# Output units in two sets of banks by turns, and the last output tile of each norm made token half by token half

**Trace summary.** How to read it: one execution, slowest core, us unless ns; L and a number is a source line. 1 busy time by engine, 2 the same in 40 slices (tenths; PEclk the granted TensorE clock), 3 DMA queues, 4 the chain that set the end, 5 groups by cost and what they waited for, 6 DMA issues and landing times.

```text
span 2466.0 us, 45016 instructions
## 1 busy us (share of the span) xinstructions
PE 2378.3 (96%) x19391; PEld 2248.4 (91%) x19391; DVE 1006.9 (41%) x1240; ACT 805.6 (33%) x1021; POOL 72.0 (3%) x147
## 2 busy tenths in 40 slices
PE   8999998999999999999998999998998988999997
PEld 8999998898988989999998999998886578999997
DVE  3232335355454753333335233335114675333244
ACT  3322224445445342222224222214112644222222
POOL 1000000101111000000000000000000000000000
PEclk9999999999999999999999999999999999999999
DMA  5522223445455322222222222222797922222221
GB/s 174 123 87 100 79 93 110 159 177 201 148 196 173 103 69 103 85 96 87 83 94 84 87 85 102 78 95 83 274 348 284 399 104 73 98 85 91 92 89 53
DMA packets 62307, 317.21 MB, mean 129 GB/s; under 512 B 7691, under 2 KB 7739, under 8 KB 40675
## 3 DMA queue, kind: packets, MB, share of 16 engines
q1 hardware_dynamic: 46226, 260.13, 29.2%
q0 software_dynamic: 15952, 55.22, 7.0%
HBM read 287.37 MB, written 27.95 MB: 128 GB/s over the span
## 4 chain that ended last, share of the span: by engine, by line
PE 87%; DVE 4%; DMA 3%; ACT 2%; issue 1%; SPq 1%; POOL 0%; ACTq 0%; DVEq 0%; POOLq 0%
PE PS L618 71%; PE PS L595 7%; DMA WR<-w_in 2%; PE PS L772 1%; PE PS L779 1%; PE PS L885 1%; DMA KPG<-cache_kt 1%; PE PS L897 1%; PE PS L874 1%; DVE X L1341 1%; PE PS L719 1%; DVE XL L1353 1%; DVE X L1347 1%; PE PS L817 1%; PE PS L697 1%
## 5 line engine op out<-in xcount | busy, mean ns | idle before, releaser
L618 PE MATMUL PS<-XH,WH 128*128 128x260 f32 x3776 | 766.2, 284 | 4.9 <-ACT SG L972 2.2
L618 PE MATMUL PS<-XH,WL 128*128 128x260 f32 x3776 | 760.8, 283 | 0.0
L618 PE MATMUL PS<-XL,WH 128*128 128x260 f32 x3776 | 759.4, 283 | 0.0
L1279 DVE TENSOR_TENSOR WL<-WR,WH 128x2048 fp32r<-128x2048 f32 x184 | 421.6, 2291 | 814.6 <-ACT WH L949 811.1
L618 PEld LDWEIGHTS PS<-XH,WH 128*128 128x128 f32 x3776 | 582.5, 188 | 16.3 <-issue 14.7
L618 PEld LDWEIGHTS PS<-XH,WL 128*128 128x128 f32 x3776 | 581.9, 188 | 0.0
L618 PEld LDWEIGHTS PS<-XL,WH 128*128 128x128 f32 x3776 | 580.5, 188 | 0.0
L949 ACT ACTIVATE WH<-WR 128x2048 fp32r<-128x2048 f32 x179 | 341.8, 1910 | 443.2 <-PE PS L618 315.5
L618 PE MATMUL PS<-HH,WH 128*128 128x260 f32 x1344 | 272.6, 284 | 5.8 <-DVE X L1288 5.8
L618 PE MATMUL PS<-HH,WL 128*128 128x260 f32 x1344 | 270.2, 282 | 0.0
L618 PE MATMUL PS<-HL,WH 128*128 128x260 f32 x1344 | 269.7, 282 | 0.0
(11 more groups left out here) (220 smaller groups left out, 1797.8 us busy)
## 6 DMA issues: line engine op xcount, KB each, us to landing
WR<-w_in SPq DMA_DIRECT2D x88, 1024.0 KB, 4.8
WR<-w_out SPq DMA_DIRECT2D x32, 1024.0 KB, 4.9
WR<-w_ret_in SPq DMA_DIRECT2D x24, 1024.0 KB, 4.8
SB<-state POOLq DMA_DIRECT2D x32, 512.0 KB, 5.5
state_s<-SB POOLq DMA_DIRECT2D x32, 512.0 KB, 5.0
PG<-cache_kt SPq DMA_DIRECT2D x32, 512.0 KB, 4.7
KPG<-cache_kt SPq DMA_DIRECT2D x32, 512.0 KB, 7.6
PG<-cache_v SPq DMA_DIRECT2D x32, 512.0 KB, 5.8
```

What stands on the lines that cost most here:

```text
L618: mm = pe.matmul(PS[:, base + 2 * c + h, 0:HALF], w[:, r, k, c * P:c * P + P], tile(a, k0 + k, h), start=(first and k == 0 and n == 0), st ...
L1279: dve.tensor_tensor(WL[:, r, :, :], WR[:, r, :, :], WH[:, r, :, :].bitcast(F32), ALU.subtract).then_inc(lo_ready, 1)
```

**Old kernel.**

| | before |
|---|---|
| median of 3 runs | 2471.32 us |
| profiled execution, its own time | 2467.85 us |
| its span in the trace | 2466.0 us |
| TensorE matmul busy | 2378.3 us (96%) |
| VectorE busy | 1006.9 us (41%) |
| ScalarE busy | 805.6 us (33%) |
| mean granted TensorE clock | 0.989 |

**Task.**

```python
D_MODEL = 1024; SEQ = 512; DEC_BATCH = 8; FFN_DIM = 2816; DEPTH = 2

def layer_norm(x, g, b):
    xf = x.astype(jnp.float32)
    mu = jnp.mean(xf, -1, keepdims=True)
    var = jnp.mean(jnp.square(xf - mu), -1, keepdims=True)
    return ((xf - mu) * lax.rsqrt(var + LN_EPS) * g + b).astype(x.dtype)

def post_norm(x, fx, g, b):
    return layer_norm(DEEPNORM_ALPHA * x + fx, g, b)

def swiglu(x, w_in, w_out):
    gate, up = jnp.split(x @ w_in, 2, axis=-1)
    return (jax.nn.silu(gate) * up) @ w_out

# in trunk(), for each layer l:
    x = post_norm(x, 0.5 * swiglu(x, ffn_w_in[l, 0], ffn_w_out[l, 0]), ln_g[l, 0], ln_b[l, 0])
    ...                                     # h: retention or differential attention
    x = post_norm(x, h, ln_g[l, 1], ln_b[l, 1])
    x = post_norm(x, 0.5 * swiglu(x, ffn_w_in[l, 1], ffn_w_out[l, 1]), ln_g[l, 2], ln_b[l, 2])
```

**Change tried.** The output units of the FFNs alternate between banks 4 to 7 (first and third step) and banks 0 to 3 (second and fourth). In each step the wait for free banks is now for another event (`free` and the new wait on `acc_ready`). The last output tile ahead of each norm (`split`) runs all products of the first token half, signals `early_done`, and then all of the second; residual, sum, square and sum of squares of that tile are done half by half, the last tile goes into ACC too, and the norm's sums over the partitions run half by half from ACC alone.

```diff
             def unit(..., base=0, between=None, split=False):
...
-                    for k in range(nk):
-                        for w, a, n in ((WH, xh, 0), (WH, xl, 1), (WL, xh, 2)):
-                            for h in range(2):
-                                mm = pe.matmul(PS[:, base + 2 * c + h, 0:HALF], w[:, r, k, c * P:c * P + P],
-                                               tile(a, k0 + k, h),
-                                               start=(first and k == 0 and n == 0),
-                                               stop=(last and k == nk - 1 and n == 2))
-                    mm.then_inc(half_done, 1)
+                    for hs in ((0,), (1,)) if split and c else ((0, 1),):
+                        for k in range(nk):
+                            for w, a, n in ((WH, xh, 0), (WH, xl, 1), (WL, xh, 2)):
+                                for h in hs:
+                                    mm = pe.matmul(PS[:, base + 2 * c + h, 0:HALF], w[:, r, k, c * P:c * P + P],
+                                                   tile(a, k0 + k, h),
+                                                   start=(first and k == 0 and n == 0),
+                                                   stop=(last and k == nk - 1 and n == 2))
+                        mm.then_inc(early_done if hs == (0,) else half_done, 1)
...
                 def outs(i, fresh):
                     for j in range(6):
                         k0 = UK * (j % 3)
+                        p = 2 * i + j // 3
+                        if j == 0 and i:
+                            pe.wait_ge(acc_ready, 9 * ln + 2)
                         unit(i * 6 + (UB[f"out{n}"] + j), j % 2, min(UK, FT - k0), k0, HH, HL, j % 3 == 0,
-                             j % 3 == 2, (h_ready, 11 * (n + 1)) if fresh and j == 0 else
-                             (res_done, i * 2 + (4 * ln + j // 3)),
-                             (hh_ready, hl_ready, FT * n + k0) if fresh and j < 3 else None,
-                             mid=ln if fresh and j == 3 else None)
+                             j % 3 == 2, (None, (h_ready, 11 * (n + 1)), (res_done, 4 * ln + 1), (res_done, 4 * ln + 2))[p],
+                             (hh_ready, hl_ready, FT * n + k0) if p == 0 else None,
+                             mid=ln if p == 1 and j == 3 else None, base=4 if p % 2 == 0 else 0, split=i == 1 and j == 5)
...
             def layer_norm(n):
-                pe.wait_ge(acc_ready, 7 * n + 7)
-                over_partitions(4, ACC[:, :], True, False)
-                pe.wait_ge(res_done[1], 4 * n + 4)
-                over_partitions(4, X[:, KT - 1, :], False, True).then_inc(mean_ready, 1)
-                pe.wait_ge(sqa_ready, 7 * n + 7)
-                over_partitions(6, ACC2[:, :], True, True).then_inc(sqm_done, 1)
+                for h in range(2):
+                    pe.wait_ge(acc_ready, 9 * n + 8 + h)
+                    mean = over_partitions(4, ACC[:, :], (h,))
+                    pe.wait_ge(sqa_ready, 8 * n + 7 + h)
+                    squares = over_partitions(6, ACC2[:, :], (h,))
+                mean.then_inc(mean_ready, 1)
+                squares.then_inc(sqm_done, 1)
...
# retention output: split=i == 3 and r == 1; attention output: split=j == 3
...
# ScalarE
+            def last_squares(n):
+                act.wait_ge(sqa_ready, 8 * n + 5)
+                for h in range(2):
+                    cols = slice(h * HALF, (h + 1) * HALF)
+                    if h == 0:
+                        act.wait_ge(res_half, n + 1)
                     else:
+                        act.wait_ge(res_done[1], 4 * n + 4)
+                    act.activation(SQ[:, 1, cols], X[:, 7, cols], ACT.Square).then_inc(sq_ready, 1)
 
             def layer_norm(n, next_units=None):
-                squares(n, 7)
+                last_squares(n)
...
# VectorE, residual(): the banks follow the step
+                base = 4 if n not in (1, 4) and d // 2 % 2 == 0 else 0
+                dve.scalar_tensor_tensor(x, tile_ps(d % 2, base), scale, x, ALU.mult, ALU.add).then_inc(res_done[d % 2], 1)
...
# VectorE, last_tiles()
-                residual(n, 7, half + 1, scale)
-                total_squares(n, 7)
+                for h in range(2):
+                    cols = slice(h * HALF, (h + 1) * HALF)
+                    if h == 0:
+                        dve.wait_ge(early_done, n + 1)
+                    else:
+                        dve.wait_ge(half_done, half + 1)
+                    x = X[:, 7, cols]
+                    done = res_done[1] if h else res_half
+                    dve.scalar_tensor_tensor(x, PS[:, 2 + h, 0:HALF], scale, x, ALU.mult, ALU.add).then_inc(done, 1)
+                    dve.wait_ge(done, 4 * n + 4 if h else n + 1)
+                    dve.wait_ge(acc_ready, 9 * n + 7)
+                    dve.tensor_tensor(ACC[:, cols], ACC[:, cols], x, ALU.add).then_inc(acc_ready, 1)
+                    dve.wait_ge(sq_ready, (KT + 1) * n + 8 + h)
+                    dve.wait_ge(sqa_ready, 8 * n + 6)
+                    dve.tensor_tensor(ACC2[:, cols], ACC2[:, cols], SQ[:, 1, cols], ALU.add).then_inc(sqa_ready, 1)
```

More of the change, by code:

```diff
@@ L328, in trunk_kernel @@
         res_done = [sem("res_done0"), sem("res_done1")]
+        res_half = sem("res_half")
+        early_done = sem("early_done")
         new_step = sem("new_step")
@@ L575, in _, with unit @@
         def _(pe):
-            def unit(u, r, nk, k0, xh, xl, first, last, free, fresh=None, mid=None, base=0, between=None):
+            def unit(u, r, nk, k0, xh, xl, first, last, free, fresh=None, mid=None, base=0, between=None, split=False):
                 def tile(a, k, h):
@@ L659, in outs, with over_partitions @@
-                             mid=ln if fresh and j == 3 else None)
+                             j % 3 == 2, (None, (h_ready, 11 * (n + 1)), (res_done, 4 * ln + 1), (res_done, 4 * ln + 2))[p],
+                             (hh_ready, hl_ready, FT * n + k0) if p == 0 else None,
+                             mid=ln if p == 1 and j == 3 else None, base=4 if p % 2 == 0 else 0, split=i == 1 and j == 5)
                 outs(0, True)
                 outs(1, False)
-            def over_partitions(bank, tile, start, stop):
-                for h in range(2):
+            def over_partitions(bank, tile, halves=(0, 1)):
+                for h in halves:
@@ L666, in over_partitions @@
                     mm = pe.matmul(PS[:, bank + h, 0:HALF], ONES[:, :], tile[:, h * HALF:(h + 1) * HALF],
-                                   start=start, stop=stop)
+                                   start=True, stop=True)
                 return mm
             def near_mean(n):
-                pe.wait_ge(acc_ready, 7 * n + 1)
-                over_partitions(4, ACC[:, :], True, True).then_inc(near_done, 1)
+                pe.wait_ge(acc_ready, 9 * n + 1)
+                over_partitions(4, ACC[:, :]).then_inc(near_done, 1)
@@ L798, in _ @@
                          (og_hi, og_lo, UK * r) if i == 0 else None, mid=1 if i == 1 and r == 0 else None,
+                         split=i == 3 and r == 1,
                          between=(None if i else (4, lambda: states_by_q(RH - 1, 1)) if r == 0 else
@@ L934, in _ @@
                 unit(UB["o"] + j, j % 2, UK, 0, HH, HL, True, True, (res_done, 4 * 4 + j), (og_hi, og_lo, 4 * RH) if j == 0 else None,
-                     mid=4 if j == 1 else None)
+                     mid=4 if j == 1 else None, split=j == 3)
             layer_norm(4)
@@ L1008, in squares @@
                         act.wait_ge(cent_ready, KT * n + 4)
-                    else:
-                        act.wait_ge(res_done[d % 2], 4 * n + d // 2 + 1)
-                        act.wait_ge(sqa_ready, 7 * n + max(1, d - 2))
-                    act.activation(SQ[:, d % 2, :], X[:, d, :], ACT.Square).then_inc(sq_ready, 1)
+                    elif d < 7:
+                        act.wait_ge(res_done[d % 2], 4 * n + d // 2 + 1)
+                        act.wait_ge(sqa_ready, 8 * n + max(1, d - 2))
+                    if d < 7:
+                        act.activation(SQ[:, d % 2, :], X[:, d, :], ACT.Square).then_inc(sq_ready, 1)
+            def last_squares(n):
[4 more added lines that the diff above has]
+                        act.wait_ge(res_half, n + 1)
+                    else:
+                        act.wait_ge(res_done[1], 4 * n + 4)
+                    act.activation(SQ[:, 1, cols], X[:, 7, cols], ACT.Square).then_inc(sq_ready, 1)
             def layer_norm(n, next_units=None):
-                squares(n, 7)
+                last_squares(n)
                 act.wait_ge(mean_ready, n + 1)
-                act.wait_ge(sqa_ready, 7 * n + 6)
+                act.wait_ge(sqa_ready, 8 * n + 6)
                 act.activation(halves(MSQ), PS[:, 4:6, 0:HALF], ACT.Square, scale=1.0 / D).then_inc(msq_ready, 1)
@@ L1287, in residual @@
                     dve.wait_ge(cent_ready, KT * (n + 1))
```

(9 more changed lines are left out.)

**After the run.** The edit saved 0.55% of the run time.

The changed kernel takes 2458.57 us (median of 5 runs, 2451.81 to 2460.0); the kernel before, timed beside it, 2471.32 us. The ratio is 0.9945, 95% interval 0.993 to 0.9961, so it is faster by 9.6 to 17.3 us. The profiled execution took 2458.56 us with a span of 2456.8 us, 9.2 us shorter than the profiled span before.

A forecast was written before the change was run, and what follows sets the result against it. The prediction took TensorE to bound the kernel where the change acts, so only its waits count: 6.4 us from the banks plus 2.4 from the norms, 8.8 us faster, gave 2462.5 us, 8 times in 10 between 2458.5 and 2466.5.

The forecast's parts named there:

- the norms: At each of six norms, work by token halves was to save 0.4 us, 2.4 us in all.
- Direction and place: Faster by over 0.2%: 0.78, within 0.2%: 0.16, slower: 0.06; only TensorE's waits at bank hand-overs and norms count.
- the mechanism at the banks: At FFN output stages, TensorE writes banks 4 to 7, which nobody is still reading, so both waits vanish.
- the term for the banks: In four FFN output stages, waits of 1.0 and 0.6 us each should vanish, 6.4 us in all.
- the old distance: In the norm, VectorE's subtraction that makes the variance follows 1.41 us after the square of the mean starts.
- The way to the slow side: Split tile's 240 matmuls into one bank at 0.29 us instead of 0.12: 41 us cost, about 2503 us; slower: 0.06.

**Why the prediction fell short, and which term was too small.**

The forecast was 2462.5 us, 8.8 us faster: 6.4 from TensorE's waits at the PSUM banks, 2.4 from the norms, with a range of 2458.5 to 2466.5. The measured median of 2458.57 us stands at the range's very edge, and the ratio applied to 2471.32 us gives 2457.7, outside it. Direction and place held, and so did the mechanism at the banks; the term for the banks was too small. With that term as the traces give it, 8.4 us, the forecast would have been 2460.5 us, inside the range; what the first timing shows beyond that is not explained (see the end of this section).

**The main cause: TensorE no longer waits at two bank hand-overs of each FFN.** A hand-over is the point at which the matmuls of one step end and those of the next begin. At the first, into the output stage, TensorE waited until VectorE had multiplied the last gate and up tiles; at the second, from the first pair of output tiles to the second, for the residual addition in the same banks. With the two sets of banks alone the kernel took 2462.01 us, ratio 0.9967 (0.9956 to 0.9978), most of the gain; with the last tile and the norms by token halves alone 2468.29 us, ratio 0.9992; the kernel before, timed beside both, 2469.63 us. The step that failed is the size of these hand-overs: the prediction took the recorded idle time, 1.0 and 0.6 us in each of four FFNs, 6.4 us. Start to start in the traces the two cost 1.22 and 0.88 us, 8.4 us in all. The first one in the second FFN, in the kernel before and in the changed kernel (start, us, instruction, count, idle before it and what ended that):

```profile
1169.41 0.40 PE L618 MATMUL PS<-XH,WL 128*128 128x260 f32 x2
1170.80 0.47 PE L595 MATMUL PS<-HH,WH 128*128 128x260 f32 x2 [0.99 <-DVE HF L1409]
1171.11 0.28 PE L595 MATMUL PS<-HH,WL 128*128 128x260 f32 x1
...
1165.70 0.40 PE L621 MATMUL PS<-XH,WL 128*128 128x260 f32 x2
1165.94 0.40 PE L597 MATMUL PS<-HH,WH 128*128 128x260 f32 x2
1166.18 0.40 PE L597 MATMUL PS<-HH,WL 128*128 128x260 f32 x2
```

From the first start to the third it is 1.70 us before and 0.48 after. The whole second FFN, first matmul to last, went from 388.05 to 385.97 us, 2.1 us less. With the first wait alone put back into the changed kernel, 2463.12 us against 2458.49, the profile wrote 1.0 us idle again, while the first output matmul started about 1.15 us later than in the changed kernel.

The reason is in the way the rows are written: two matmuls in the stream start 0.24 us apart, but their row is 0.40 us long, because each matmul's recorded time overlaps the next one's. The gap in the record starts at the recorded end of the last matmul, 0.16 us later than the moment at which the next would have started; and the first pair after the wait takes 0.31 us instead of 0.24. So each hand-over costs some 0.23 us more than its idle time says. The Trainium skill, "Perfetto Trace Analysis", section "Tensor Engine Instruction (MATMUL, LD_WEIGHTS)", says that the end of a matmul in the profile is an estimate made from the instruction's size, not an observation. The traces agree: 0.99 us of idle time stands in the row above where the starts are 1.15 us further apart.

**The norms.** Forecast: 0.4 us for each of six, 2.4 us. Measured: 0.41 us, 2.5 us in all, in the changed kernel and with the halves alone alike. But the sum was right with two wrong halves. Forecast was that ScalarE's square of the mean comes some 0.4 us earlier and that VectorE's subtraction that makes the variance follows at the old distance. The square starts 1.68 us after the last addition's start instead of 1.94, only 0.26 us gained: half an addition, half of the sum and half a ones product took 0.46, 0.48 and 0.74 us from start to start, where the forecast had 0.4, 0.4 and 0.65, some 1.5 with hand-overs. The other 0.15 us come from the variance, which follows 1.25 us after the square of the mean instead of 1.41. In the kernel before, the squares' sums were what it waited for last: with the banks alone, where the norm is the old one, the ones product on the squares ends at 904.32 + 1.14 = 905.46 us and the variance starts at 905.50. The prediction had said that the first centring (VectorE's subtraction of the mean from the first tile, which runs just ahead of the variance) sets it; that became true only with the change, in which the products on the squares end at 397.58 + 2.30 = 399.88 us, well ahead of the variance at 400.71. That the total came out as forecast is luck.

**What did not happen.** The way to the slow side was that the split tile, which sends its matmuls into one bank for a whole half, would run at 0.29 us per matmul, as the products with the matrix of ones do, and cost 41 us. They start 0.12 us apart, as with alternating banks.

**What is left over.** 8.4 + 2.5 = 10.9 us by the traces; the two timings of the whole change gave ratios of 0.9945 (9.6 to 17.3 us) and 0.9959 (6.2 to 13.8 us), both of which hold it. Whether the 12.75 us between the medians of the first timing exceed these 10.9 by more than scatter stays open. The granted clock does not show as a source of the gain: its mean was 0.986 to 0.988 in the eleven timed executions of the changed kernel and 0.987 to 0.990 in the 26 of the kernel before beside its parts, no higher. The profiled spans differ by 9.2 us only, and not all of what is missing was traced. Up to the first norm 1.4 us are gained instead of 2.1 (the last matmul ahead of it ends at 397.74 us instead of 399.16). Stages whose hand-overs the change leaves alone also come out differently: the stretch from the first norm's end to the last output matmul before the second, which holds the retention, took 497.68 us before, 496.23 in the trace of the 2456.8 us span and 497.70 in the other trace of the changed kernel; the attention's stretch 349.74, 351.61 and 349.06.

The starts of two like stages in one trace of the changed kernel, the second FFN's and the third FFN's, show how far the granted clock moves a stage (columns: stretch; its length, PE busy and matmuls; PEld, DVE, ACT, POOL likewise; granted clock, DMA share, GB/s). The second FFN's, the start as a whole, the four microseconds behind it, and two parts of the start:

```profile
907.60:918.00 10.40, 8.75 (x55) 8.54 (x56) 9.29 (x12) 9.31 (x14) 0.00 (x0) 0.80 0.00 0
918.00:922.00 4.00, 4.00 (x36) 4.00 (x35) 3.77 (x3) 2.73 (x4) 0.00 (x0) 1.00 0.00 0
...
908.00:910.00 2.00, 2.00 (x11) 2.00 (x11) 1.81 (x3) 2.00 (x4) 0.00 (x0) 0.50 0.00 0
...
916.00:918.00 2.00, 0.43 (x3) 0.43 (x4) 1.52 (x2) 2.00 (x4) 0.00 (x0) 1.00 0.00 0
```

The third FFN's, first the same stretches counted from the stage's start, then two parts of its beginning:

```profile
1300.40:1311.00 10.60, 8.82 (x57) 8.61 (x58) 9.37 (x13) 9.51 (x14) 0.00 (x0) 0.82 0.01 2
1311.00:1315.00 4.00, 4.00 (x23) 4.00 (x23) 3.89 (x3) 2.51 (x3) 0.00 (x0) 0.57 0.00 0
...
1301.00:1303.00 2.00, 2.00 (x11) 2.00 (x11) 1.97 (x4) 2.00 (x4) 0.00 (x0) 0.50 0.00 0
...
1309.00:1311.00 2.00, 0.64 (x5) 0.64 (x6) 1.40 (x3) 2.00 (x4) 0.00 (x0) 1.00 0.00 0
```

Both begin at the lower level (0.50, that is 1.2 GHz) after the idle time of the norm. In both the clock was back at full when TensorE ran out of normed tiles, with 0.43 us of work in the 2 us from 916 and 0.64 in the 2 us from 1309. In the second FFN it stayed there. In the third it was at the lower level once more for most of the 4 us from 1311, with TensorE now busy throughout, and 23 matmuls were issued instead of 36. That FFN took 387.44 us from its first matmul to its last, the other 385.97: 1.5 us. Why one fell and the other did not is not shown. The change did not bring it: in the kernel before the same pair took 389.59 and 388.05 us, with the same stretch in the third FFN (from 1317, below), so an FFN became 2.1 us shorter in both, and the stretch has no part in the difference of these two spans. In the other trace of the changed kernel the second FFN had such a stretch (387.5 us) and the third had none (from 1313, the line behind):

```profile
1317.00:1321.00 4.00, 4.00 (x23) 4.00 (x22) 3.79 (x3) 2.70 (x3) 0.00 (x0) 0.57 0.00 0
...
1313.00:1317.00 4.00, 4.00 (x36) 4.00 (x35) 3.85 (x3) 2.31 (x3) 0.00 (x0) 1.00 0.00 0
```

The Trainium skill, "TensorE: Matmul & The Clock Gate", section "What's actually happening", says that the number of matmuls at the lower clock at a kernel's start differs between runs of the same kernel. The traces show such a difference inside the kernel: at the same place in the third FFN of two executions of the changed kernel, 23 matmuls in one and 36 in the other.

**What to carry to other kernels.**

When a matmul stream stops for a wait, size the gain of removing the wait by the distance between starts, compared with the pace of the stream, and not by the idle time in the row: with the short matmuls here (0.12 us apart, 0.28 us long in the record) the idle time was a fifth to a quarter too small. Where a second set of banks is free, let the next step write there. Here the wait for the addition stood only behind the step that works on its two tiles by turns, so that both end together (0.65 us); behind the steps that finish one tile ahead of the other no such wait showed. Splitting a last tile in two shortens a chain by less than half of each operation (half of a 0.70 us addition took 0.43 us), and by no more than the next link that takes over.

**What the runs showed of the hardware that was not expected.**

Matmuls of 260 columns that accumulate one after another into a single bank keep the same pace, 0.12 us, as with two banks by turns. After the idle time of a norm the granted clock was at half; in some FFNs a second such stretch followed, some 10 us after the first matmul and behind about 2 us in which TensorE had little work (0.64 us), and made the FFN 1.5 us longer. It came in the third FFN of the kernel before and of one trace of the changed kernel, and in the second FFN of the other trace; an equally thin 2 us (0.43 us of work) in another FFN was not followed by one.
